# Making an expert's hidden product once on VectorE and copying its high half on ScalarE

**Profile.** How to read it: one execution, slowest core, us unless ns; L and a number is a source line. 1 busy time by engine, 2 the same in 40 slices (tenths; PEclk the granted TensorE clock), 3 DMA queues, 4 the chain that set the end, 5 groups by cost and what they waited for, 6 DMA issues and landing times.

```text
span 745.8 us, 13100 instructions
## 1 busy us (share of the span) xinstructions
PE 713.7 (96%) x4839; PEld 567.5 (76%) x4839; DVE 643.8 (86%) x575; ACT 523.9 (70%) x571; POOL 148.4 (20%) x190
## 2 busy tenths in 40 slices
PE   4999799998899999999999999999999999999994
PEld 4785685545778888888888888888888888888873
DVE  4635776756779999999999999999999999999995
ACT  4011233644568888888888888888888888888883
POOL 5502100040141112221111122211111122111000
PEclk9999899999699999999999999999999999999998
DMA  8999998823398999999999999999999999999901
GB/s 304 347 379 391 386 403 343 314 83 145 137 322 311 380 382 377 381 383 375 375 377 374 386 368 384 383 378 371 380 374 382 383 377 380 377 382 377 356 1 60
DMA packets 102154, 249.20 MB, mean 334 GB/s; under 512 B 5266, under 2 KB 5326, under 8 KB 100078
## 3 DMA queue, kind: packets, MB, share of 16 engines
q1 hardware_dynamic: 99648, 244.33, 88.3%
q0 software_dynamic: 1008, 3.31, 1.2%
q10 hardware_dynamic: 1470, 1.22, 0.5%
HBM read 247.78 MB, written 1.07 MB: 334 GB/s over the span
## 4 chain that ended last, share of the span: by engine, by line
PE 90%; DVE 4%; DMA 3%; ACT 1%; issue 1%; ACTq 0%; DVEq 0%; SPq 0%
PE PS L1485 48%; PE PS L1473 8%; PE PS L1434 6%; PE PS L1191 4%; PE PS L1452 4%; PE PS L1443 4%; PE PS L1352 3%; PE PS L1235 3%; PE PS L1247 2%; DVE MOD L784 1%; DMA W<-in_w_in_dram 1%; DMA PT<-in_pre_mix_gain_dram 1%; DMA W<-in_w_ada_dram 1%; PE PS L1146 1%; PE PS L1264 1%
## 5 line engine op out<-in xcount | busy, mean ns | idle before, releaser
L1033 DVE TENSOR_TENSOR WL<-W,WH 128x2048 fp32r<-128x2048 f32 x185 | 417.5, 2296 | 9.1 <-ACT WH L688 9.1
L688 ACT CAST WH<-W 128x2048 fp32r<-128x2048 f32 x185 | 346.6, 1907 | 0.0
L1485 PE MATMUL PS<-WH,XT 128*128 128x512 f32 x512 | 142.5, 400 | 1.4 <-DVE XT L1052 1.4
L1485 PE MATMUL PS<-WL,XT 128*128 128x512 f32 x508 | 138.2, 393 | 0.0
L1485 PEld LDWEIGHTS PS<-WL,XT 128*128 128x128 f32 x508 | 95.3, 188 | 22.4
L1485 PEld LDWEIGHTS PS<-WH,XT 128*128 128x128 f32 x512 | 93.7, 188 | 21.3 <-DVE XT L1052 1.5
L457 POOL COPY cur<-PG 128x2 f32 (+1 forms) x31 | 5.7, 184 | 369.7 <-PE PS L1463 369.4
L1485 PE MATMUL PS<-WH,HT 128*128 128x512 f32 x248 | 69.6, 402 | 1.6 <-DVE HT L1064 1.6
L1485 PE MATMUL PS<-WL,HT 128*128 128x512 f32 x248 | 67.7, 395 | 0.0
L469 POOL CAST cur<-PG 128x6 bf16 (+1 forms) x31 | 58.5, 1887 | 0.0
L1485 PEld LDWEIGHTS PS<-WH,HT 128*128 128x128 f32 x248 | 44.3, 188 | 16.4 <-issue 8.0
(11 more groups left out here) (227 smaller groups left out, 887.4 us busy)
## 6 DMA issues: line engine op xcount, KB each, us to landing
W<-in_w_gate_dram SPq DMA_DIRECT2D x64, 1024.0 KB, 8.1
W<-in_w_down_dram SPq DMA_DIRECT2D x64, 1024.0 KB, 6.3
W<-in_w_up_dram SPq DMA_DIRECT2D x63, 1024.0 KB, 9.5
W<-in_w_ada_dram SPq DMA_DIRECT2D x16, 1024.0 KB, 7.7
W<-in_w_in_dram SPq DMA_DIRECT2D x12, 1024.0 KB, 8.4
W<-in_w_ada_dram SPq DMA_DIRECT2D x16, 512.0 KB, 5.8
W<-in_w_out_dram SPq DMA_DIRECT2D x4, 1024.0 KB, 8.0
toe<-line_dram POOLq DMA_DIRECT2D x1, 1536.0 KB, 12.2
```

The lines of the kernel that those rows point to most:

```text
L688: nc.scalar.copy(WH[(UPE * odd + u) % SPLITS][:], source).then_inc(hi_ready, 1)
L1033: nc.vector.tensor_tensor(low, source, WH[(UPE * odd + u) % SPLITS][:].bitcast(f32), ALU.subtract).then_inc(lo_ready, 1)
L1485: last = nc.tensor.matmul(PS[:, bank, :], lhsT, w[:, q * 512:(q + 1) * 512], start=begin, stop=end)
```

**Timings so far.**

| what | value |
|---|---|
| median of 3 runs | 747.18 us (745.7 to 748.9) |
| profiled execution, its own time | 747.51 us |
| its span | 745.8 us |
| busy PE / PEld | 713.7 us (96%) / 567.5 us (76%) |
| busy DVE | 643.8 us (86%) |
| busy ACT | 523.9 us (70%) |
| HBM read | 247.78 MB, 334 GB/s over the span |

**Reference program.**

```python
D_MODEL, SEQ, N_EXPERTS, EXPERT_FF = 1024, 256, 32, 512

def expert(acc, prm):
    wg, wu, wd, gt = prm
    hid = jax.nn.silu(h @ wg) * (h @ wu)
    return acc + gt[:, None] * (hid @ wd), None

out, _ = lax.scan(expert, jnp.zeros_like(h), (w_gate, w_up, w_down, gates.T))
```

**Patch.** VectorE makes the product once, in f32 (`HID`). ScalarE copies it into the f32r high half of `HT`, in a new step `hidden_high` between its copy of the next expert's tokens and the first of that expert's weight halves. VectorE waits for that copy and then subtracts as before. The copy of one expert waits until the down product of the expert before it has been used.

```diff
+                def hidden_high(n):
+                    act.wait_ge(hid_step, n + 1)
+                    if not isinstance(n, int) or n:
+                        act.wait_ge(split_used, n * UPE)
+                    nc.scalar.copy(HT[:, :, 0, :], HID[:]).then_inc(hid_high, 1)
+
...
                         tokens(n)
+                        if turn:
+                            hidden_high(n - 1)
                         split_high(i, odd, 0)
                         split_high(i, odd, 1)
...
                 up_half(end - 1)
+                hidden_high(end - 1)
...
                     dve.wait_ge(silu_ready, n + 1)
                     dve.wait_ge(gt_mm, n + 1)
-                    nc.vector.tensor_tensor(HT[:, :, 0, :], SG[:].rearrange("p (k s) -> p k s", k=FC),
-                                            PS[:, 0, FC * SLOTS:].rearrange("p (k s) -> p k s", k=FC), ALU.mult).then_inc(hid_step, 1)
                     nc.vector.tensor_tensor(whole, SG[:], PS[:, 0, FC * SLOTS:], ALU.mult).then_inc(hid_step, 1)
-                    dve.wait_ge(hid_step, n * 2 + 2)
+                    dve.wait_ge(hid_step, n + 1)
+                    dve.wait_ge(hid_high, n + 1)
                     nc.vector.tensor_tensor(HT[:, :, 1, :], HID[:], HT[:, :, 0, :].bitcast(f32), ALU.subtract).then_inc(hid_ready, 1)
```

More of the change, by code:

```diff
@@ L210, in build @@
         group_sub, group_exp, pair_sub, pair_exp = (sem(n) for n in ("group_sub", "group_exp", "pair_sub", "pair_exp"))
-        gate_turned = sem("gate_turned")
+        gate_turned, hid_high = sem("gate_turned"), sem("hid_high")
         first_onehot, gates_ready, pg_filled = (sem(n) for n in ("first_onehot", "gates_ready", "pg_filled"))
```

**Predicted.** The prediction took VectorE's nearly full round to bound the expert ring: 1.54 us lost per expert, less 0.27 to 0.30 us returned, about 1.24 us in each of 31 rounds, 38 us, giving 785 us, range 774 to 793 us.

**Effect.** The kernel now needs 4.4% more time.

The changed kernel takes 779.01 us, the median of four runs (777.27 to 780.34), against 746.44 us for the kernel before, run beside it (744.79 to 748.9). The ratio is 1.0438, with a 95% interval of 1.0403 to 1.0474: slower by 32.6 us. The profiled execution's span went from 745.8 to 778.5 us.

A forecast was written before the change was run, and what follows sets the result against it.

The forecast's parts named there:

- VectorE's round is full, so what lengthens it lengthens the time: Expert stage: VectorE waits only about 0.3 us per expert in a 16.62 us ring, so lengthening its round lengthens the ring.
- ScalarE cannot run ahead, since each round's copy waits for that round's product: ScalarE's queue in each expert round: its copy waits again for VectorE's product, so it cannot get ahead; no separate size.
- The ring of six high buffers: Weight high halves from ScalarE to VectorE: in the rival, these buffers let the halves still arrive in time.
- 1.54 us are lost where the round begins: VectorE before its three weight subtractions: stands until about 449.5 for the first weight half, began at 447.96 before; 1.54 us per expert.
- 0.27 to 0.30 us of it come back: Later in VectorE's round: its earlier wait of 0.27 to 0.30 us is recovered, as ScalarE has idle time to catch up.
- the idle time that the prediction named: ScalarE's own idle time in each round, 0.83 us ahead of the tokens alone, in which it could catch up.
- The rival: Expert ring: TensorE alone sets it, halves arrive in time, VectorE gains 0.33 us in 31 rounds: 737 us; chance of faster 0.02.

**Why the prediction was right in its cause and its loss a sixth too high.**

The main cause of the measured loss of 32.6 us (746.44 to 779.01 us) is the order of ScalarE's work. The copy of the hidden high half stands ahead of the next expert's first weight half and waits for VectorE's product. The weight half stands behind it in ScalarE's queue and starts only after it (461.56 us, the copy at 461.24), and VectorE, the engine that needs it next, starves. Before the change ScalarE split that weight half while VectorE was still at the tokens and the product. With that wait alone put into the kernel before, with no copy and with both products left on VectorE, the kernel took 783.32 us, the whole loss. With the copy made by VectorE, and ScalarE's order as before, it took 745.8 us, no loss.

- VectorE's round is full, so what lengthens it lengthens the time: right, with little room to spare. Before, VectorE was idle some 0.3 us in a round of 16.62 us. The page hides this, as it gives VectorE's busy share as 86% of the span; in the stretch from 300 to 640 us VectorE was busy 98% of the time (333.42 of 340 us). TensorE was full too (its matmuls 340.00 of 340 us) and set the round: it held 90% of the chain of work that ended last. After the change it held 18%, and VectorE's share rose from 4% to 36%.
- ScalarE cannot run ahead, since each round's copy waits for that round's product: right. The trace after shows ScalarE waiting 65.3 us for the product in 32 waits, and VectorE 41.1 us for weight halves where it waited 9.1 before. The ring of six high buffers did not help: with the copy moved behind the first weight half, that half began right behind the tokens (440.86 us, the tokens at 440.38), so that its buffer and its weights were there, and only the engine that fills it was blocked.
- 1.54 us are lost where the round begins: right. The weight subtractions start 3.29 us after the token split instead of 1.76, which is 1.53 us later.
- 0.27 to 0.30 us of it come back: this term was mis-sized. 0.45 us came back, so that the round grew by 1.08 us and not 1.24, and the time by 32.6 us and not 38. Taken from the timelines: 0.35 us in the second half of the round (the wait of 0.27 us is gone, and with it 0.08 us, since instructions that follow each other without a gap overlap: three of 2.28 us took 6.68 us together), 0.01 us in the output step, and 0.09 us in the first three weight subtractions, which took 6.61 us from the first start to the next step's start instead of 6.70. The prediction counted the wait only. Nor did ScalarE catch up in the idle time that the prediction named: it still stood 0.83 us ahead of the tokens, 27.1 us in 32 waits against 28.1 before. What went were its waits for TensorE ahead of the gate values, 29.4 us before and 5.6 after, and ahead of the output, 17.3 and 0.6.
- The rival, in which TensorE alone sets the round, the weight halves still arrive in time and the product saved on VectorE gives 737 us: did not come, as the halves came late. Its first part held, and its number did not follow from it: where TensorE sets the round, 0.33 us less on VectorE would give nothing back. No run shortened VectorE's round by as much. With the copy made by VectorE the saving was spent again (the weight subtractions started 1.72 us after the token split instead of 1.76), and the time stayed.
- TensorE's gap of 1.20 us ahead of the down product, 0.23 before, looks like a cause and is a result. It was there, 1.02 us long, in the kernel that had the wait alone and whose low half came as early after the token split as before. With the copy moved behind the first weight half the low half came later still, 1.99 us after the token split instead of 1.55, and the kernel got faster, 766.86 us. There TensorE stood 0.81 us for the late low half, which kept the round at 17.21 us, so a move of the copy mends part of the loss and brings a smaller one.

What stays open is why the first three weight subtractions ran 0.09 us shorter; the last section says which of them it was and what goes with it, but no run tried it alone.

**What to carry to other kernels.**

A short instruction moved to an engine with idle time can cost what that engine has queued behind it, and not its own 0.41 us alone: ask which wait it brings into the queue, and whom the instructions behind it feed. Where two engines feed each other in turn, try to do first what the other needs next and has its inputs already, here the weight half. That order gave back 12 of the 33 us (779.01 to 766.86 us); the rest came back only with the copy out of ScalarE's queue (745.8 us). An engine with 70% busy time over the span may have no room at the one place in the round where its partner waits for it.

**What the runs showed of the hardware.**

GpSimd's busy time fell from 148.4 to 90.8 us, though it does the same work. Its cast of 128x6 numbers took a median of 2.005 us in the kernel before and 0.183 us after. The timeline of GpSimd, first in the kernel before, then in the changed one:

```profile
448.38 2.00 POOL L469 CAST cur<-PG 128x6 bf16 x1
```

```profile
461.43 0.18 POOL L469 CAST cur<-PG 128x6 bf16 x1
```

Before, the cast starts while VectorE is in the first of the weight subtractions that began at 447.96. That one lasts 2.37 us, to 450.33, and the cast ends at 450.38, 0.05 us after it. In the changed kernel it starts in a gap of VectorE's weight subtractions and takes a tenth of the time. The Trainium skill, in "SBUF — State Buffer", section "Who interferes with whom", says that a VectorE instruction with two inputs in SBUF contends with a GpSimd instruction that reads SBUF, and that the order of issue decides which of the two blocks. This trace agrees: the cast, which reads `PG` in SBUF and came second, took 2.00 us against 0.18.

The three weight subtractions beside which a GpSimd cast stood blocked took 6.78 us (the kernel before, and the one with the copy on VectorE); in the three kernels where the cast was done before them they took 6.69 to 6.70. The difference lies in one of the three, the one under which the cast starts: in the kernel before it is the first, with 2.37 to 2.39 us in all 29 rounds with such a cast, and with the copy on VectorE, where the cast comes later, it is the second, with 2.38 us in 28 of 29 rounds (in the other it is the first, with 2.42). No other weight subtraction of the five kernels took more than 2.30 us. So VectorE seems to pay some 0.09 us for the cast that it holds up; but no run changed GpSimd's work alone, so that it is not shown that the one makes the other.

The copy of 128x256 f32 to f32r from SBUF took 0.29 us on VectorE and 0.41 us on ScalarE.
